# A hybrid decoder block on eight cores: the running state's copy, the z gate's product and the prefix' sums of squares move within their engines' programs

**Profiler page.** How to read it: one execution, slowest core, us unless ns; L and a number is a source line. 1 busy time by engine, 2 the same in 40 slices (tenths; PEclk the granted TensorE clock), 3 DMA queues, 4 the chain that set the end, 5 groups by cost and what they waited for, 6 DMA issues and landing times.

```text
span 2523.1 us, 34463 instructions; the slowest of 8 cores (2518.8 to 2523.1 us)
## 1 busy us (share of the span) xinstructions
PE 2328.0 (92%) x11906; PEld 1099.4 (44%) x11906; DVE 1222.4 (48%) x1996; ACT 761.4 (30%) x1561; POOL 360.0 (14%) x422
## 2 busy tenths in 40 slices
PE   4799799777888799999999999999999999999995
PEld 3444445344444344444444444444444444444442
DVE  4658555667799866522223343132231321324768
ACT  2363213777766666511101210000000000001332
POOL 0000000111133200000003322102112112023400
PEclk9899899988899999999999999999999999999997
DMA  9655524211122122144448337443434343454403
GB/s 248 142 126 134 103 53 84 51 35 34 35 51 51 34 52 43 32 78 84 84 84 200 74 52 121 81 80 71 81 70 84 67 81 73 80 100 84 84 1 133
DMA packets 35192, 205.28 MB, mean 81 GB/s; under 512 B 4176, under 2 KB 6608, under 8 KB 14544
## 3 DMA queue, kind: packets, MB, share of 16 engines
q0 software_dynamic: 23936, 159.13, 35.0%
q1 hardware_dynamic: 11088, 43.96, 5.4%
HBM read 352.62 MB, written 8.39 MB: 143 GB/s over the span
## 4 chain that ended last, share of the span: by engine, by line
PE 79%; DVE 10%; issue 5%; ACT 5%; DMA 1%; DVEq 0%; ACTq 0%; POOLq 0%; SPq 0%; POOL 0%
PE pb L532 59%; PE pb L871 12%; DVE arena L1335 2%; PE pb L698 1%; ACT L1078 1%; DVE arena L1356 1%; ACT pb L1092 1%; PE pb L780 1%; DVE arena L1463 1%; DVE arena L1471 1%; PE pb L797 1%; PE pb L789 1%; ACT arena L1025 1%; PE pb L778 1%; PE pb L610 1%
## 5 line engine op out<-in xcount | busy, mean ns | idle before, releaser
L532 PE MATMUL pb<-arena 128*128 128x512 bf16 x7872 | 1768.6, 385 | 38.4 <-DVE arena L1356 18.4
L532 PEld LDWEIGHTS pb<-arena 128*128 128x128 bf16 x7872 | 773.2, 99 | 978.5 <-issue 103.4
L871 PE MATMUL pb<-arena 128*128 128x512 bf16 x1408 | 304.9, 379 | 6.8 <-DVE arena L1617 6.8
L1225 ACT ACTIVATE arena<-pb 128x512 f32<-128x512 f32 x88 | 52.2, 597 | 784.5 <-DVE pb L1597 784.5
L871 PEld LDWEIGHTS pb<-arena 128*128 128x128 bf16 x1408 | 137.4, 98 | 174.3 <-issue 9.6
L1581 DVE TENSOR_TENSOR arena<-pb,arena 128x512 f32<-128x512 f32 x192 | 132.9, 692 | 153.7 <-PE pb L871 153.3
L1597 DVE TENSOR_TENSOR pb<-pb,arena 128x512 f32<-128x512 f32 x120 | 83.5, 699 | 252.3 <-PE pb L532 251.7
L1617 DVE TENSOR_TENSOR arena<-pb,arena 128x512 bf16<-128x512 f32 x88 | 60.9, 692 | 244.4 <-PE pb L532 244.4
L1798 POOL TENSOR_TENSOR arena<-arena 128x512 f32<-128x512 f32 x88 | 111.2, 1264 | 234.3 <-ACT arena L1225 234.3
L1195 ACT ACTIVATE arena<-pb 128x512 f32<-128x512 f32 x64 | 38.2, 597 | 244.8 <-PE pb L532 244.8
L1682 POOL DMA_DIRECT2D arena<-w_in x56 | 31.0, 554 | 497.6 <-PE pb L532 405.7
(11 more groups left out here) (209 smaller groups left out, 2013.0 us busy)
## 6 DMA issues: line engine op xcount, KB each, us to landing
arena<-w_in POOLq DMA_DIRECT2D x56, 1024.0 KB, 9.0
arena<-w_gate POOLq DMA_DIRECT2D x22, 1024.0 KB, 8.5
arena<-w_up POOLq DMA_DIRECT2D x22, 1024.0 KB, 8.6
arena<-w_down POOLq DMA_DIRECT2D x20, 1024.0 KB, 7.8
arena<-xpq SPq DMA_DIRECT2D x4, 2048.0 KB, 25.1
arena<-xq SPq DMA_DIRECT2D x4, 2048.0 KB, 14.8
arena<-x SPq DMA_DIRECT2D x8, 1024.0 KB, 12.6
arena<-w_ssd_br POOLq DMA_DIRECT2D x8, 1024.0 KB, 8.9
```

Of the source, the lines that this page charges most:

```text
L532: ins = e.matmul(out=bk[:, 0:MW], lhsT=wb[:, k, cb * 128:(cb + 1) * 128], rhs=(src[k][:, tg * MW:(tg + 1) * MW] if src is MG else src[:, k ...
L871: ins = e.matmul(out=bk[:, 0:MW], lhsT=wdn[:, k, cb * 128:(cb + 1) * 128], rhs=ACTT[:, ring + k, tg * MW:(tg + 1) * MW], start=(k == 0), s ...
L1225: e.activation(out=sgf[cb][tg], in_=acc.bank(("gate", gi, pp, cb, tg))[:, 0:MW], func=AF.Silu).then_inc(s_acc_act, 1)
```

**Timings so far.**

| what | value |
|---|---|
| time, median of 3 runs | 2525.85 us (2524.78 to 2811.84) |
| the profiled execution: its own time | 2524.69 us |
| its span, from the first to the last instruction (core 1) | 2523.1 us |
| all cores' spans | 2518.8 to 2523.1 us, granted clock 0.964 to 0.968 |
| PE busy over the span | 2328.0 us (92%) |
| stretch 0 to 80 us | PE busy 39.10, DVE 42.18, ACT 23.85 us |
| stretch 500 to 700 us (mostly conv steps) | PE busy 157.79, DVE 143.76, ACT 150.73 of 200 us, granted clock 0.87 |
| stretch 700 to 860 us (z steps) | PE busy 135.15, DVE 145.61, ACT 103.59 of 160 us, granted clock 0.94 |
| PE's waits for L1478 (the z product), 440 to 960 us | 17.2 us in total, 17 times |

**Task.**

```python
u = rmsnorm(h, g_mix[i])
proj = u @ w_in[i]
q, k, v, z, xbc, dt_raw, g_a, g_s = jnp.split(proj, offsets, axis=-1)
...                                   # branch A: sliding-window attention
xbc = jax.nn.silu(causal_depthwise_conv(xbc, conv_w[i], conv_b[i])).astype(f32)
y = ssd_chunked(xh, dt, a_neg, bm, cm)    # chunks of 128, state carried from chunk to chunk
y = (y + d_skip[i][:, None] * xh).reshape(b, s, D_INNER)
y = rmsnorm(y * jax.nn.silu(z.astype(f32)), g_ssd[i], SSM_NORM_EPS)
out_s = y @ w_ssd_br[i]
merged = jax.nn.sigmoid(g_a) * out_a + jax.nn.sigmoid(g_s) * out_s
h = h + merged @ w_o[i]
h = h + (jax.nn.silu(f @ w_gate[i]) * (f @ w_up[i])) @ w_down[i]       # f = rmsnorm(h)
h = h + jax.nn.sigmoid(rmsnorm(h) @ w_ple_gate[i]) * (p[i] @ w_ple_proj[i])
return rmsnorm(h, g_final)

def step(carry, inp):                 # in ssd_chunked: the state of one chunk to the next
    st, dec = inp
    return carry * dec[..., None, None] + st, carry
```

**Change tried.** Three things change places, each in its own engine's program; no operation, size or buffer is different.

1. TensorE: all four `mean_square(q)` stand ahead of the ticks. Before, quarters 2 and 3 stood behind the first two projections of the prefix, which wait for `UTp` of quarters 0 and 1.
2. ScalarE: in a step that has it, the state's copy (`Sbf`, L1124 before) is the first operation, with its two waits; before, it came behind the exponentials of the decays (`ssd_exp_out`, `ssd_exp_in`).
3. VectorE: `zsilu2`, (1 + tanh) z, opens a z step; before, it came behind the scan's work of the step (`ssd_by_token`, `ssd_mt`, `ssd_state_add`, `ssd_y`).

```diff
@@ block.tensor
-                mean_square(0)
-                mean_square(1)
+                for q in range(NQ):
+                    mean_square(q)
 
                 for t in range(TICKS):
                     d = PT_DENSE[t]
-                    if t == 2:
-                        mean_square(2)
-                        mean_square(3)
@@ block.scalar
                 for t in range(XT):
                     u = t - T0
+                    if 0 <= u - 6 < NSQ and ssd_at(u - 6)[2] == 0 and ssd_at(u - 6)[1] < NT - 1:
+                        g = ssd_at(u - 6)[0]
+                        e.wait_ge(s_yr_dve, yrb.freed(("st", u - 6)))
+                        e.wait_ge(s_yr, yrb.filled(("y", u - 5)))
+                        e.activation(out=Sbf[:, g, :], in_=S32[:, g, :], func=AF.Copy).then_inc(s_sb, 1)
                     if 0 <= u - 1 < NSQ:
                         if ssd_at(u - 1)[2] == 0:
                             ssd_copies(u - 1)
                         ssd_exp_out(u - 1)
                     if 0 <= u - 2 < NSQ:
                         ssd_exp_in(u - 2)
-                    if 0 <= u - 6 < NSQ and ssd_at(u - 6)[2] == 0 and ssd_at(u - 6)[1] < NT - 1:
-                        g = ssd_at(u - 6)[0]
-                        e.wait_ge(s_yr_dve, yrb.freed(("st", u - 6)))
-                        e.wait_ge(s_yr, yrb.filled(("y", u - 5)))
-                        e.activation(out=Sbf[:, g, :], in_=S32[:, g, :], func=AF.Copy).then_inc(s_sb, 1)
@@ block.vector
                 for t in range(XT):
                     u = t - T0
+                    if 0 <= t - 1 - NX < NZ:
+                        zsilu2(t - 1 - NX)
                     ...
                         ssd_y(u - 5)
-                    if 0 <= t - 1 - NX < NZ:
-                        zsilu2(t - 1 - NX)
```

**Outcome.** New time over old: 0.9894, so faster.

The changed kernel took 2496.69 and 2499.01 us against 2522.98 to 2525.85 us before: a ratio of 0.9894, 95% interval 0.9866 to 0.9923, so about 27 us or 1.1% less. (Its other runs, from 2586.77 us upward, were slowed down on the chip at a lower clock and stay out of the comparison.) Forecast were 2471 us, 55 us less, with a range that began at 2452 and ended at 2503 us; the gain is half of it.

What follows compares the result with a forecast made beforehand. TensorE, busy 92% of the span, was taken as the bound, with time to win only from idle and low-clock stretches. Prefix 15.5 + conv steps 39 + z steps 1 = 55 us less: 2471 us, range 2452 to 2503.

Steps and rivals of the forecast that it cites:

- The prefix: Start of kernel: TensorE sums quarters 2 and 3 15.9 us earlier, third projection near 63.6 instead of 79.49; about 15.5 us less.
- The conv steps: 15 steps where TensorE waits 45.8 us for the state's copy: 2.6 us each, 39 us less, between 16 and 48.
- The first half: Conv steps: decays start about 629.85 instead of 630.94 us, once L1094 frees their bank; 1.1 us a step.
- The second half: Conv steps: idle stretch shrinks from 3.2 to under 2 us, slow projection (5.65 us) runs at full clock (3.6); up to 2 us more.
- the lowest value that the forecast had for these steps: Conv steps: 16 us won if the clock is still low, against 39 us expected.
- The clock term: Conv steps: projection behind the idle stretch at full clock, 3.6 us instead of 5.65; up to 2 us more a step.
- The z steps: VectorE busy 145.6 of 160 us, the rest mostly gaps between dependent operations; its pace, not order, counts: 1 us won.
- The strongest way to the other side: Z steps: VectorE waits for each tanh; 32 steps lose up to 2.8 us each, 90 us, about 2560 us; slower: 0.04.

**Why the prediction was wrong.**

**The prefix was right.** The forecast took 15.5 us off the start, since quarters 2 and 3 of the prefix' squares could be summed about 15.9 us earlier and the two projections ahead of them fit into a wait. The third projection now starts 14.1 us earlier (79.49 to 65.40 us on the slowest cores), and the dt projection, behind the next ones, 17.5 us earlier on the median core (101.8 to 84.3 us). Part of that is clock: the projections from the third on took 20.88 us up to the dt projection instead of 22.62, with 2.25 us of idle ahead of them instead of 9.15. The rest is a spread between cores (99.97 to 104.73 us before). It stays: the scan's first output comes 17.6 us earlier, and with the copy's or the z product's move alone, without this part, it did not move (459.4 and 458.8 us against 458.9).

**The conv steps were the failed term: 39 us forecast, 12.6 us measured.** This is the main cause of the missing time. A conv step that copies the scan's state made TensorE wait for that copy, and behind the idle stretch a projection ran at low clock. The forecast gave each of 15 such steps 2.6 us: 1.1 us because the decays start earlier, and the other 1.5 us because the idle stretch would fall under 2 us and TensorE would then keep its full clock. The first half was right in kind and too large. The decays do wait for the bank that ScalarE's exponentials free (43.1 us of waits, 8.5 us before), and in one pair of steps read in both traces they start 1.2 us earlier. But 0.5 us of this is the small products ahead of them, which no longer stand behind the idle stretch and run at low clock. At full clock a pair falls from 12.48 to 11.79 us, by 0.7 us. The second half was wrong. The idle stretch is 2.4 us, and the low clock still comes in most pairs. Before the change it lay partly over the short products and partly over the projection (4.19 us in that pair); now it lies wholly over the projection, 5.30 us where 16 such products at full clock take 3.62 us. On average a pair falls only from 14.2 us to 13.2 or 13.3 us. Filling the idle stretch with products that nobody reads shows the size: conv steps 184.8 us instead of 204.8 with all three changes, and 193.7 instead of 217.4 us with the order of before. That makes a square:

| conv steps, us | idle stretch empty | idle stretch filled |
|---|---|---|
| order of before | 217.4 | 193.7 |
| copy first | 204.8 | 184.8 |

The clock costs 23.7 us before and 20.0 us after the change; the copy's place is worth 8.9 us at full clock and 12.6 us as it stands. So of the 39 us forecast, the decays' earlier start gave 8.9 us where 15 x 1.1 = 16.5 were counted, and the clock 3.7 us where 15 x 1.5 = 22.5 were counted. Even the lowest value that the forecast had for these steps, 16 us with the clock still low, was too high. The Trainium skill, "TensorE: Matmul & The Clock Gate", section "HAM oscillation — how this bites in real kernels", tells of a kernel whose waits of about 3 to 5 us between bursts of products bring the clock down again in every round. The trace agrees that the price is paid again and again, with a slow projection in 12 or 13 of 15 rounds; it differs in the length, since waits of 2.4 us, shorter than the page's, were enough here.

A second fault lay in the reading. The one pair that the sum was built on had a projection of 5.65 us and lasted 15.4 us, the longest kind on that core: two of 14 pairs lasted that long, and the average was 14.16 us. The clock term of up to 2 us was the upper end of a spread, read from one row.

**The z steps: 1 us forecast, 0.6 us measured, by luck.** I held that VectorE's pace sets these steps (busy 162.6 of 179.2 us), that its idle time is mostly gaps between dependent operations, and that its order changes nothing. The first is right, the other two are not. The copy's part alone makes the z steps 171.3 us instead of 179.2, the z product's part alone 172.8 us, and both together 178.6 us. With the prefix' part and the copy's, but the z product where it was, they take 171.3 us again and the whole kernel gains 1.5% (0.9829 to 0.9864) instead of 1.1%. So the z product's move, added to the copy's, costs 7.3 us. VectorE's time on core 4 says where:

| z steps, core 4, us | length | VectorE busy | VectorE idle | granted clock |
|---|---|---|---|---|
| before | 179.2 | 162.6 | 16.6 | 0.99 |
| copy's move alone | 171.2 | 153.6 | 17.6 | 0.99 |
| z product's move alone | 172.9 | 161.6 | 11.3 | 0.96 |
| all three changes | 178.6 | 167.7 | 10.8 | 0.95 |
| all but the z product's move | 171.3 | 153.2 | 18.0 | 0.99 |
| all three, GpSimd's sums cut | 158.6 | 145.8 | 12.9 | 0.99 |

The z product's move takes 5 to 7 us out of VectorE's idle time, with or without the copy's. The copy's move takes 9 us out of its busy time, though VectorE does the same 314 operations. Together the gain in idle time stays, but the busy time comes out 14 us above that with the copy's move alone.

What links them is GpSimd. Timeline of the changed kernel, core 4, 772 to 786 us (L1446 is VectorE's sum into the state, L1115 ScalarE's copy of the state, L1752 GpSimd's scaling of the state, L1702 its sum of z squares, L1460 VectorE's last step of the scan's output):

```profile
773.77 0.68 DVE L1446 TENSOR_TENSOR arena<-arena,pb 128x512 f32<-128x512 f32 x1
...
774.60 0.63 ACT L1115 ACTIVATE arena<-arena 128x512 bf16<-128x512 f32 x1 [2.30 <-DVE arena L1446]
774.80 0.51 PE L673 MATMUL pb<-arena 128*128 128x512 bf16 x1 [2.86 <-DVE arena L1446]
...
775.38 1.03 POOL L1752 TENSOR_TENSOR arena<-arena 128x512 f32<-128x512 f32 x1 [2.75 <-ACT arena L1115]
775.41 2.42 DVE L1460 SCALAR_TENSOR_TENSOR arena<-arena 128x128 bf16<-128x128 bf16 x2
776.38 1.30 POOL L1702 TENSOR_TENSOR arena<-arena 128x512 f32<-128x512 f32 x1
...
780.93 0.61 DVE L1460 SCALAR_TENSOR_TENSOR arena<-arena 128x128 bf16<-128x128 bf16 x2
```

With the z product first, VectorE comes later to the state's sum (L1446). ScalarE's copy, now at the head of its step, waits for it and runs at once when it ends; that releases GpSimd's scaling of the state just when VectorE reaches L1460, which takes 2.42 us beside GpSimd and 0.61 us alone. The kernel before has this landing too (2.13 us for the same operations at 787.56 us, beside the scaling from 787.23 us on, core 4). With the copy's move only, the scaling comes half a microsecond behind the start of these operations (core 4, 788 to 802 us, the kernel with that part alone; L1463 and L1755 are L1460 and L1752):

```profile
795.92 0.61 DVE L1463 SCALAR_TENSOR_TENSOR arena<-arena 128x128 bf16<-128x128 bf16 x2
796.39 1.04 POOL L1755 TENSOR_TENSOR arena<-arena 128x512 f32<-128x512 f32 x1 [6.26 <-ACT arena L1118]
```

Cutting GpSimd's sums of z squares to 8 columns took the z steps from 178.6 to 157.0 us with VectorE's program untouched: that GpSimd's work stretches VectorE's, and that this stretch sets the z steps, is shown. Which landings make the 7.3 us between the orders is read from the traces and was not tried by itself. It is not the scaling alone. An estimate over all operations of the z steps on core 4, each against the shortest of its line: beside the scaling (L1752), L1460 is stretched by 8.9 us with all three changes and by 0.9 us with the copy's alone; beside the sums (L1702), L1440 (the product of decays and scores) by 9.9 against 1.1 us, and L1460 by 8.4 against 3.9 us. The z gate's last scaling (L1470) goes the other way by 6.3 us. Where no GpSimd operation runs beside them, L1460 and L1440 are stretched by 0.5 us in all or less. The clock is a small share at most: it is 0.95 with all three changes and 0.99 with the copy's alone, but with the z product's move alone it is 0.96 and the z steps are still 6.4 us shorter than before, and the kernel before has z steps of 180.0 us on a core at 0.95 and 179.4 us on one at 0.99.

The Trainium skill, "SBUF — State Buffer", section "Who interferes with whom", says that a VectorE instruction with two inputs in SBUF contends with a GpSimd instruction that reads SBUF, and that one with at most one input there, outside the two-port modes, does not. The rows agree: L1460 and L1440, with both inputs in SBUF, have means of 607 and 723 ns with all three changes and 414 and 457 ns with the copy's alone, while the z product, with one input in PSUM, has 680 and 679 ns. The z gate's last scaling, with a single input in SBUF, is stretched too (0.49 us alone, 1.30 us beside a GpSimd sum; 549 and 776 ns on average); whether it runs in a two-port mode no run here shows.

**The sum.** 17.6 + 12.6 + 0.6 = 30.8 us by stages on the median core, 29.8 us by its span, 25.6 us on the slowest core, against 55 us. The strongest way to the other side, that VectorE would stand waiting for each tanh and lose up to 2.8 us a step, did not happen: VectorE waited for a tanh once in the z steps, 3.3 us, on six of the cores, and three times, 5.8 us in all, on cores 0 and 6; TensorE does run ahead.

**What to carry to other kernels.**

When an operation that ends a wait is moved forward, look for the next wait on the same engine before counting the gain: here 45.8 us of waits for the copy went and those for a bank rose from 8.5 to 43.1 us, and the change won only what lay between the two ends. Price TensorE's clock from the rows behind idle stretches of the new length, and from many rounds rather than one; a gap of 2.4 us a round still cost 20 us over 14 rounds. Where an engine's work is stretched by a neighbour's, test moves one at a time and together: two moves that gave 7.9 and 6.4 us alone gave 0.6 us as a pair.

**What the runs showed of the hardware.**

- With idle stretches of about 2.4 us in pairs of 13.5 us, TensorE fell to its lower clock (1.2 of 2.4 GHz) again in most pairs: the projection of 16 products took 5.30 us instead of 3.62 us, and products without use in the gap (2.32 us) kept it at 3.62 us.
- The same idle stretch did not cost the same each time: behind 3.2 us of idle, the projection of 16 products took 4.0 to 5.65 us on the slowest core of the kernel before. Filling 13 such stretches won 23.7 us, and filling 14 of 2.4 us in the changed kernel 20.0 us.
- Two VectorE operations on 128x128 bf16 took 0.61 us alone and 2.42 us beside two GpSimd operations of 1.03 and 1.30 us. Over the z steps, cutting 26 of GpSimd's sums from 34.2 us to 6.2 us made these steps 21.6 us shorter.
